# A two-layer decoder trunk on one core: GpSimd's low part of each weight block in four instructions of 512 columns instead of two of 1024

### What is the reference?

```python
D_MODEL, SEQ, DEPTH, D_FF = 1024, 512, 2, 4096

def squared_relu_mlp(h, w1, w2):
    return jnp.square(jax.nn.relu(h @ w1)) @ w2

def ple_inject(x, p_i, g, w_up, w_gate):
    gate = jax.nn.sigmoid(rmsnorm(x, g) @ w_gate)
    return x + (p_i @ w_up) * gate

def reference(x, p, norm_g, mlp_w1, mlp_w2, ple_w_up, ple_w_gate, ...):
    for layer in range(DEPTH):
        h = rmsnorm(x, norm_g[layer, 0])
        if layer < N_A_LAYERS:
            x = x + rwkv7_time_mix(h, ...)
        else:
            x = x + diff_attention(h, k_sh, v_sh, ...)
        x = x + squared_relu_mlp(rmsnorm(x, norm_g[layer, 1]), mlp_w1[layer], mlp_w2[layer])
        x = ple_inject(x, p[layer], norm_g[layer, 2], ple_w_up[layer], ple_w_gate[layer])
    return x
```

### Which lines change?

The low part of a block of 2048 columns was two GpSimd subtractions of 1024 columns, of which the second adds to `w_lo`. It becomes four of 512 columns, of which the fourth adds to `w_lo`. The waits ahead of them, the data and the other engines' programs are the same.

```diff
                 if not first:
                     pool.wait_ge(s.pe_step, 8 * (n - 1))
                 if rng.stop == 2048:
-                    front = slice(0, 1024)
-                    pool.tensor_tensor(wlo[:, par, front], wraw[:, par, front], whi[:, par, front].bitcast(F32),
-                                       ALU.subtract)
-                    rng = slice(1024, 2048)
+                    for c in range(0, 1536, 512):
+                        piece = slice(c, c + 512)
+                        pool.tensor_tensor(wlo[:, par, piece], wraw[:, par, piece], whi[:, par, piece].bitcast(F32),
+                                           ALU.subtract)
+                    rng = slice(1536, 2048)
                 pool.tensor_tensor(wlo[:, par, rng], wraw[:, par, rng], whi[:, par, rng].bitcast(F32),
                                    ALU.subtract).then_inc(s.w_lo, 1)
```

### What did one profiled run look like?

One profiled execution on the slowest core, in us unless ns is written; L12 is line 12 of the kernel. 1 busy time (PEld: TensorE's weight loads), 2 busy tenths in 40 slices (PEclk: granted clock), 3 DMA queues, 4 the chain that ended last, 5 costly groups with the idle time before them and its releaser, 6 DMA issues.

```text
span 1461.9 us, 23258 instructions
## 1 busy us (share of the span) xinstructions
PE 1388.5 (95%) x9043; PEld 1161.7 (79%) x9043; DVE 703.3 (48%) x1116; ACT 618.7 (42%) x924; POOL 543.1 (37%) x311
## 2 busy tenths in 40 slices
PE   6999998789999999999999999999999999999998
PEld 5767887775878888888878787766878888888877
DVE  6899987658354200432148463277453201341153
ACT  7885626455433221333254442486342212232352
POOL 3121012214533544344442244345435443535432
PEclk9999999999999999999999999999999999999999
DMA  6222200301223333323223422200222333232321
GB/s 198 77 67 79 66 1 3 125 4 58 87 87 115 99 116 99 103 87 112 90 95 116 145 87 87 87 1 30 87 87 86 115 118 98 87 115 87 114 87 58
DMA packets 119900, 126.43 MB, mean 86 GB/s; under 512 B 6268, under 2 KB 114556, under 8 KB 119816
## 3 DMA queue, kind: packets, MB, share of 16 engines
q1 hardware_dynamic: 119120, 123.99, 26.0%
q0 software_dynamic: 320, 0.66, 0.2%
q10 hardware_dynamic: 376, 0.61, 0.2%
HBM read 123.12 MB, written 2.12 MB: 86 GB/s over the span
## 4 chain that ended last, share of the span: by engine, by line
PE 72%; DVE 11%; ACT 7%; issue 7%; POOL 2%; ACTq 0%; POOLq 0%; DVEq 0%
PE pb L634 20%; PE pb L636 19%; PE pb L635 19%; ACT whi L1485 3%; DVE xl L2464 2%; POOL wlo L528 2%; PE pb L1358 1%; PE pb L764 1%; PE pb L1326 1%; PE pb L1328 1%; PE pb L1327 1%; PE pb L1385 1%; DVE xl L2118 1%; PE pb L1367 1%; ACT KV L1733 1%
## 5 line engine op out<-in xcount | busy, mean ns | idle before, releaser
L525 POOL TENSOR_TENSOR wlo<-wraw,whi 128x1024 fp32r<-128x1024 f32 x96 | 227.8, 2373 | 655.5 <-ACT whi L1485 496.4
L634 PE MATMUL pb<-xh,whi 128*128 128x512 f32 x1088 | 421.1, 387 | 11.3 <-POOL wlo L528 5.9
L636 PE MATMUL pb<-xh,wlo 128*128 128x512 f32 x1088 | 414.5, 381 | 0.0
L635 PE MATMUL pb<-xl,whi 128*128 128x512 f32 x1088 | 414.3, 381 | 0.0
L1485 ACT ACTIVATE whi<-wraw 128x2048 fp32r<-128x2048 f32 x108 | 206.3, 1910 | 225.0 <-PE pb L636 222.0
L634 PEld LDWEIGHTS pb<-xh,whi 128*128 128x128 f32 x1088 | 206.9, 190 | 63.5 <-issue 23.0
L528 POOL TENSOR_TENSOR wlo<-wraw,whi 128x1024 fp32r<-128x1024 f32 x96 | 232.9, 2426 | 0.0
L636 PEld LDWEIGHTS pb<-xh,wlo 128*128 128x128 f32 x1088 | 206.8, 190 | 29.4
L635 PEld LDWEIGHTS pb<-xl,whi 128*128 128x128 f32 x1088 | 207.1, 190 | 28.5 <-issue 1.0
L634 PE MATMUL pb<-hid_h,whi 128*128 128x512 f32 x512 | 194.9, 381 | 2.1 <-POOL wlo L528 2.1
L635 PE MATMUL pb<-hid_l,whi 128*128 128x512 f32 x512 | 194.2, 379 | 0.0
(11 more groups left out here) (324 smaller groups left out, 1808.4 us busy)
## 6 DMA issues: line engine op xcount, KB each, us to landing
wraw<-in_mlp_w_dram SPq DMA_DIRECT2D x128, 512.0 KB, 4.3
wraw<-in_rwkv_w_rkvo_dram SPq DMA_DIRECT2D x32, 512.0 KB, 4.4
wraw<-in_ple_w_gate_dram SPq DMA_DIRECT2D x16, 512.0 KB, 4.4
xtok<-in_x_dram SPq DMA_DIRECT2D x8, 512.0 KB, 6.1
wraw<-in_diff_w_q_dram SPq DMA_DIRECT2D x8, 512.0 KB, 4.0
wraw<-in_w_k_shared_dram SPq DMA_DIRECT2D x8, 512.0 KB, 4.4
wraw<-in_w_v_shared_dram SPq DMA_DIRECT2D x8, 512.0 KB, 4.3
wraw<-in_diff_w_o_dram SPq DMA_DIRECT2D x8, 512.0 KB, 3.9
```

What stands on the lines that cost most here:

```text
L525: pool.tensor_tensor(wlo[:, par, front], wraw[:, par, front], whi[:, par, front].bitcast(F32), ALU.subtract)
L634: mm(o, wh, ah, start=first, stop=False)
L635: mm(o, wh, al, start=False, stop=False)
L636: return mm(o, wl, ah, start=False, stop=last)
```

### How long did it take before?

| | |
|---|---|
| time, median of 3 runs (lowest, highest) | 1458.83 us (1457.23, 1460.25) |
| span of the profiled execution | 1461.9 us |
| busy: TensorE matmul, weight load | 1388.5 us (95%), 1161.7 us (79%) |
| busy: VectorE, ScalarE, GpSimd | 703.3 us (48%), 618.7 us (42%), 543.1 us (37%) |
| granted TensorE clock | 9 tenths or more in all 40 slices |
| DMA | 126.43 MB, 86 GB/s |
| chain that ended last | PE 72%, DVE 11%, ACT 7%, issue 7%, POOL 2% |

### Did it help?

Run time stayed within half a per cent, up by 0.30%.

| | before | after |
|---|---|---|
| median (lowest to highest), 9 runs each | 1459.22 us (1454.27 to 1460.55) | 1463.01 us (1459.32 to 1465.77) |
| ratio to before, 95% interval | | 1.0030 (1.0018 to 1.0041) |
| span of the profiled execution | 1461.9 us | 1461.6 us |
| busy PE, PEld | 1388.5, 1161.7 us | 1386.1, 1158.6 us |
| busy DVE, ACT, POOL | 703.3, 618.7, 543.1 us | 698.8, 619.3, 579.9 us |

The account below looks back on a forecast made before the run. TensorE was taken to bound the kernel; 0.26 us more per low part (perhaps 0.37) times 25 waits gave 6.5 to 9 us, taken as 6.7 us. Forecast 1465.5 us, range 1460.5 to 1470.5.

Parts of the forecast that it names:

- The place: MLP's first matrix product: low part ends a loop as long as a matmul block; elsewhere it has microseconds to spare.
- The price of an instruction: GpSimd's low part: two more instruction starts lengthen it by 0.26 us, from 4.69 to 4.95 us.
- flatter slope: GpSimd's low part: if time per column rises less than 2.13 ns, two more instructions cost perhaps 0.37 us.
- The number of times: TensorE's weight loads: the added time is paid at each of 25 waits for the low part, 6.5 to 9 us.
- lower bound: Chain that ended last: it holds only 11 pieces of low part, 26 us, so the loss is at least 3 us.
- The relief on VectorE: VectorE's xl splits: shorter GpSimd instructions could free 10% of 30 us, for about 1456 us; chance of faster 0.05.

### Why the forecast of a slower kernel held, and where its sum was too large

The prediction expected 1465.5 us (1460.5 to 1470.5), 6.7 us more than before; 1463.01 us were measured, 3.8 us more (2.6 to 6.0). The main cause: two more instructions make each low part 0.28 us longer (4.69 to 4.97 us), and in the MLPs' first product, and on balance only there, that goes to the end, once for every two blocks. With four instructions only in the 32 blocks there whose high part ScalarE makes after the two tiles of hid_h, the kernel took 1.0033 of the time of before (1.0021 to 1.0045), about 4.8 us more; with four only in the 64 other blocks it took 0.9991 (0.9980 to 1.0001); the whole change took 1.0030 (1.0018 to 1.0041).

**The place.** The prediction said that a block of matmuls (48 matmuls 0.215 us apart, 10.3 us) is as long as the loop beside it: VectorE scales the banks, ScalarE writes hid_h and then the high part, GpSimd makes the low part. That held. In the other blocks, it said, the low part has microseconds to spare. That did not hold everywhere: beside VectorE's splits of xl the low part grew from 5.29 to 6.63 us, and TensorE waited 0.70 us for it, where it had not waited before. The wait after it became shorter by as much. When ScalarE made the high part ahead of hid_h, TensorE's waits for the low part, 10.9 us in 25 cases before, shrank to one of 0.4 us, the kernel took 0.9960 of the time of before (0.9948 to 0.9973), and four instructions in place of two cost nothing on top: that kernel took 0.9953 (0.9940 to 0.9965). The gain, 5.8 us, is less than the 10.5 us of waits that went, so the waits of the weight loads are not all lost time.

**The price of an instruction.** A line through GpSimd's 1024 columns (2365 ns) and a product of 256 columns (725 ns) gave 0.26 us for two more instructions, or 0.37 with a flatter slope. Measured: 0.28 us. With eight instructions the low part took 5.55 us, 0.86 us for six more; each one costs 0.14 us from start to start. The Trainium skill, "GPSIMD Engine Reference", section 3.1, gives 4497 ns for a tensor_tensor add of 2048 columns in float32 on GpSimd. This kernel has no single instruction of that size on GpSimd, but the trace agrees within about 1%: 4.69 us in two, less one start of 0.14, is 4.55 us (an estimate).

**The number of times: the step that failed.** The prediction took the 0.26 us times 25 waits, 6.5 to 9 us with its flatter slope, and settled on 6.7 us. It had every nanosecond at each wait go to the end. Even with the measured 0.28 us, 25 times would be 7.0 us, beyond the interval's 6.0 us. The delay isn't paid once for each wait. The low part of block n starts from the end of block n - 2, not of block n - 1, because the two use the same slot. Take B for a block of matmuls, and L for the loop that starts when a block ends and runs over VectorE and ScalarE to the end of the low part of the block after next. Then block n starts at the start of block n - 2 plus B + L. So two blocks take B + L, and a longer L is paid once for two blocks, though TensorE waits ahead of both. The rows say so: two blocks took 21.06 us before and 21.39 us after, and their two waits together from 0.62 to 0.93 us (0.16 + 0.46 to 0.27 + 0.66). For 32 such blocks that makes 16 x 0.28 = 4.5 us. The waits there grew by 4.6 us, and by 4.9 us in the whole kernel, from 10.9 to 15.8. The pairs with their own spacing, not the count of waits, give the factor. The prediction's lower bound counted 11 pieces of low part on the chain that ended last; with 0.28 us that is 3.1 us, and the time alone can't tell 11 from 16, but the spacing can. It is that other count, and the lower end of the range drawn from it, that kept the measured time inside the range.

**The relief on VectorE.** The prediction named it as the strongest way to a faster kernel, 10% of the 30 us that VectorE's splits of xl have on the chain, and left it out of its sum. It is there, but at another place. Six splits beside a low part took 8.46 us with two instructions, 8.11 with four and 7.33 with eight, while the low part beside them grew from 5.29 to 6.63 and 8.65 us. Nothing came of it there, since TensorE then waited for the low part. The gain stands ahead of the query projection, where VectorE's gate products had run beside a low part: TensorE's wait for VectorE was 2.2 us in the kernel before and in each of three other kernels with two instructions there, and 0.7 to 0.8 us in the four kernels with four or eight. That is 1.5 us in one place; a wait of 0.44 us for a longer low part, ahead of the block before, goes off again. The 4.9 us of longer waits less this 1.0 us are 3.9 us, near the 3.8 us measured. But 4.9 lies in the interval too, so it is the waits in the traces that show the gain, and not the time.

The Trainium skill, "SBUF — State Buffer", section "Who interferes with whom", says that a VectorE instruction with two inputs in SBUF contends with a GpSimd instruction that reads SBUF, and that the shared port pair is an exclusive lock. By that, shorter GpSimd instructions let VectorE in sooner and GpSimd waits more often; the three sizes agree with it. How the lock changes hands no run here shows.

**The clock.** The two profiled spans, 1461.9 and 1461.6 us, hide the loss. In that execution the kernel before had two stretches at 0.89 and 0.83 of full clock that the kernel after had not. In part of them its matmuls came 0.43 us apart in place of 0.215, the lower of the two levels, 1.2 GHz; each cost some 1.5 us. A kernel with the same work as before had both again, at 0.93 from 409 to 432 us and 0.84 from 1398 to 1409 us. One with two instructions at these places and four behind hid_h had neither. Where the lower clock falls is thus no fixed property of a kernel. The mean clock over all runs was 0.9902 before (29 runs) and 0.9909 after (9 runs), if anything in favour of the slower kernel, so the clock does not explain the 0.3%.

### What carries over to other kernels?

Before a longer or shorter instruction is multiplied by a number of waits, ask which earlier event it starts from: with the two slots here it was the end of block n - 2, and then two blocks share one delay. The spacing of the same instruction over two rounds of the loop shows it at once. A helper engine's overhead counts only where its result is the last to arrive, and the view's releaser does not always name it: compare the end of the low part with the start of the load. Where it is so, moving its input ahead of unrelated work on the engine in front of it was worth more here (0.4%) than any choice of instruction size.

### What did the runs show of the hardware that was not expected?

- Beside VectorE's work a low part pays far more for being cut up than alone: from 5.29 to 6.63 and 8.65 us with two, four and eight instructions, against 4.69, 4.97 and 5.55 us alone. VectorE's six splits gained 0.35 and 1.13 us in exchange. The busy time of both engines is no measure of the outcome: beside the splits TensorE waited for the longer low part, and beside the gate products the exchange won 1.5 us.
- In the other direction, VectorE's two hid_l subtractions took 5.20 us in place of 1.61 us once they ran beside GpSimd's two long instructions, and 3.01 us beside four shorter ones. TensorE's blocks stayed 10.36 us apart in both.
- The two stretches at the lower clock that set the profiled executions of before and after apart cost some 1.5 us each, together nearly as much as the whole change. Of the four kernels with two instructions of 1024 columns at these places three had both in their profiled execution, and one had neither; of the four with four or eight instructions there none had either. What decides it is not shown.
